# Narrow HGRN2 levels between the last projection blocks, and another order of maxima and copies in attention

### Which function is being tuned?

```python
h = rms_norm(x, norm_mix_w) * (1 + sc_m) + sh_m
z = h @ w_in
fq, fk, fv, ff, su, hq, hf, hi, hg = jnp.split(z, IN_OFFSETS, axis=-1)

# forgetting attention: 6 heads x 64, blocks of 128 queries
fox_log_f = jax.nn.log_sigmoid(ff + fox_f_bias)
cum = jnp.cumsum(log_f, axis=1)
logits = q @ k.T * scale + cum[queries] - cum[keys]     # causal
o_fox = softmax(logits) @ v

# HGRN2: 6 heads, 64 x 64 state, decay per key channel
b = jnp.cumsum(log_f, axis=2)
decay = exp(where(causal, b_t - b_s, -inf))
scores = einsum('bhtd,bhsd,bhtsd->bhts', q, k, decay)
o = scores @ v + (q * exp(b)) @ state
o_hgrn = rms_norm(o, norm_w) * silu(g)

mix = concat([rms_norm(o_fox), rms_norm(o_s5), o_hgrn]) @ w_out
```

### What does the change do?

The first key unit, then the turn of the forget gate, then the second key unit are issued; the cumulated gate is made there. Levels 0 to 4 of the HGRN2 scores stand between the remaining key units, with their results in PSUM banks 4 to 7 instead of 0 to 3; tiles are laid elsewhere for that. The log-sigmoid of the forget gate moves ahead, behind the first query unit. The table `pick16` is written before the last HGRN2 product instead of after it, and the first logits wait for ten HGRN2 activations instead of twelve. In pairs 0 to 11 both turned blocks have a bank each (4 and 5), VectorE copies the first and ScalarE the second, and the value product of the pair before runs in one piece after both turns; in pairs 12 to 23 it runs in one piece between the turns. VectorE takes both maxima of the next pair before the copies of this one. Renamed banks and regions are mostly left out below.

```diff
--- before.py
+++ after.py
@@ -176,110 +176,109 @@
-        idle16 = sb("idle16", 512, BF16)
+        decay16 = sb("decay16", T, BF16)
...
-        decay16 = ra[:, 7680:8192].bitcast(BF16)
-        qz = [cut(rc, 0, 2, T), cut(rb, 0, 2, T), cut(rb, 2048, 2, T)]
-        s_blk = cut(rb, 4096, len(HG_U), 4, 2 * BLK).rearrange("p u n (g t) -> p u n g t", g=2)
+        qz = [cut(ra, 6144 + 2048 * m, 2, T) for m in range(HG_M)]
+        s_blk = cut(rc, 0, len(HG_U), 4, 2 * BLK).rearrange("p u n (g t) -> p u n g t", g=2)
...
-        cum, cum_rest = ra[0:FOX_H, 8192:8192 + T], ra[0:FOX_H, 9216:9216 + T]
-        cum16 = ra[0:FOX_H, 10240:10752].bitcast(BF16)
-        HB_T, HB_S, HB_O = [4, 5, 6, 7, 4, 5], [0, 1, 2], [6, 7, 3, 4, 5, 0]
+        cum, cum_rest = rc[0:FOX_H, 1536:1536 + T], rc[0:FOX_H, 2560:2560 + T]
+        cum16 = rc[0:FOX_H, 3584:4096].bitcast(BF16)
+        HB_T, HB_S, HB_O = [0, 1, 2, 3, 0, 1], [4, 5, 6], [7, 2, 3, 0, 1, 4]
@@ -453,13 +452,12 @@
             pool.wait_ge(sem("s5_done"), 4)
             pool.memset(decay16[0:96], 0.0).then_inc(sem("decay_zero"), 1)
             pool.wait_ge(sem("decay_zero"), 1)
-            pool.wait_ge(sem("win_mm"), unit_range("fq")[-1] + 1)
             for m in range(HG_M):
-                if m == 1:
-                    pool.wait_ge(sem("win_mm"), len(UNITS))
                 for g in range(2):
                     pool.memset(qz[m][64 * (1 - g):64 * (2 - g), g], 0.0).then_inc(sem("hg_laid"), 1)
                     pool.wait_ge(sem("hg_laid"), 2 * m + g + 1)
+            pool.wait_ge(sem("win_mm"), len(UNITS))
+            pool.wait_ge(step("cum_done"), nth("cum_done"))
             pool.memset(rc[:, 2048:8192], 0.0).then_inc(sem("hg_laid"), 1)
             pool.wait_ge(sem("hg_laid"), 7)
             for u in range(len(HG_U)):
@@ -588,7 +586,13 @@
                                bank(4 + b).rearrange("p (m s c) -> p m s c", m=4, s=S5_L), ACT.Gelu_apprx_tanh).then_inc(sem("s5_gelu"), 1)
             act.wait_ge(step("s5_glu_mm"), nth("s5_glu_mm"))
             act.activation(s5_gate.rearrange("p s n -> p (s n)"), bank(4, 4), ACT.Sigmoid).then_inc(step("s5_gate"), 1)
-            take("fq", lambda w, b: [(fq[:, w[0], 512 * w[1]:512 * w[1] + 512], b, ACT.Copy, FOX_D ** -0.5)])
+            fq_out = lambda w, b: [(fq[:, w[0], 512 * w[1]:512 * w[1] + 512], b, ACT.Copy, FOX_D ** -0.5)]
+            take("fq", fq_out, slice(0, 1))
+            act.wait_ge(sem("flog"), 1)
+            for c, (f, src, sc, bias) in enumerate(((ACT.Abs, flog, 1.0, 0.0), (ACT.Exp, fln, -1.0, 0.0), (ACT.Ln, fln, 1.0, 1.0))):
+                act.activation(fln, src, f, scale=sc, bias=bias).then_inc(sem("fln"), 1)
+                act.wait_ge(sem("fln"), c + 1)
+            take("fq", fq_out, slice(1, None))
             act.wait_ge(sem("ev_dve"), evacuated("dve", unit_range("hf")[-1]))
             act.wait_ge(step("s5_o_tr"), nth("s5_o_tr"))
@@ -666,11 +665,14 @@
             def take_turned(u):
                 p, g = u // 2, u % 2
                 i = pairs[p][0]
-                if i < 4:
+                if i < 4 and g == 0:
                     return
                 act.wait_ge(sem("f_T"), u + 1)
                 if p >= 2:
                     act.wait_ge(sem("f_pv"), p - 1)
+                if i < 4:
+                    act.copy(probT[p % 2][g][:, 0:i + 1], bank(5)[:, 0:(i + 1) * P].rearrange("p (k q) -> p k q", q=P)).then_inc(sem("fT_act"), 1)
+                    return
                 act.copy(probT[p % 2][g][:, 4:i + 1], bank(5)[:, 0:(i - 3) * P].rearrange("p (k q) -> p k q", q=P)).then_inc(sem("fT_act"), 1)
             exps(0)
@@ -948,13 +950,14 @@
             dve.tensor_reduce(sssq, s5_sq, AX_X, ALU.add).then_inc(step("sssq"), 1)
             dve.wait_ge(step("srstd"), nth("srstd"))
             dve.tensor_tensor(s5_y, s5_y, b3(srstd, S5_W), ALU.mult).then_inc(step("s5_o"), 1)
+            dve.wait_ge(sem("fln"), 3)
+            dve.scalar_tensor_tensor(out=flog, in0=flog, scalar=0.0, in1=fln, op0=ALU.min, op1=ALU.subtract).then_inc(sem("flog"), 1)
             dve.wait_ge(step("s5_o_tr"), nth("s5_o_tr"))
             for b in range(4):
                 c, s0 = b // 2, 4 * (b % 2)
                 dve.tensor_copy(cS5[:, c].rearrange("p (j s) -> p s j", s=S5_L)[:, s0:s0 + 4],
                                 bank(4 + b).rearrange("p (s j) -> p s j", s=4)).then_inc(sem("s5_done"), 1)
-            take("fk", lambda w, b: [(fk[:, w[0], 512 * w[1]:512 * w[1] + 512], b)])
             def decayed(u, x):
                 m, r = HG_U[u]
@@ -997,10 +997,16 @@
                 link(dve.tensor_tensor(cum_rest, cum_rest, cum16, ALU.subtract))
                 dve.tensor_copy(lo, cum_rest).then_inc(step("cum_done"), 1)
+            fk_out = lambda w, b: [(fk[:, w[0], 512 * w[1]:512 * w[1] + 512], b)]
+            take("fk", fk_out, slice(0, 1))
+            cumulated()
+            take("fk", fk_out, slice(1, 2))
             for k in range(8):
+                if 1 <= k <= 4:
+                    take("fk", fk_out, slice(k + 1, k + 2))
                 for u, (m, r) in enumerate(HG_U):
                     dve.wait_ge(sem("hg_mm"), 6 * k + u + 1)
-                    b = bank((6 * k + u) % 4)
+                    b = bank(4 + (6 * k + u) % 4)
                     if k == 0:
                         dve.tensor_tensor(s_blk[:, u].rearrange("p n g t -> p (n g) t"), b.rearrange("p (a t) -> p a t", t=BLK)[:, 0:8],
                                           cst[:, C_DIAG:C_DIAG + BLK].unsqueeze(1).to_broadcast([P, 8, BLK]), ALU.mult).then_inc(sem("narrow_taken"), 1)
@@ -1021,8 +1027,6 @@
                         grown(k, u - 1)
                 if k:
                     grown(k, 5)
-                if k == 6:
-                    cumulated()
             dve.wait_ge(sem("hf_grown"), 7 * 6)
             for m in range(HG_M):
                 last = dve.tensor_copy(efin[:, m], hf[:, m, P - 1:T - P:P].unsqueeze(1).to_broadcast([P, HG_D, NT - 1]))
@@ -1037,15 +1041,14 @@
                 rs = slice(512 * r, 512 * r + 512)
                 dve.wait_ge(sem("hg_powers"), u + 1)
                 dve.tensor_tensor(cHg[:, m, rs], bank(HB_O[u]), hgate[:, m, rs], ALU.mult).then_inc(sem("hg_gated"), 1)
+            dve.wait_ge(sem("hg_gated"), len(HG_U))
+            dve.tensor_copy(pick16[0:96], cst[0:96, C_DIAG:C_DIAG + FOX_H].unsqueeze(2).to_broadcast([96, FOX_H, P])).then_inc(sem("mask16"), 1)
             for u, (m, r) in enumerate(HG_U):
                 rs = slice(512 * r, 512 * r + 512)
                 dve.wait_ge(sem("hg_powers"), 12 + u + 1)
                 dve.wait_ge(sem("hg_gated"), u + 1)
                 dve.tensor_tensor(cHg[:, m, rs], cHg[:, m, rs], hg_r[u], ALU.mult).then_inc(sem("cHg_ready"), 1)
-            dve.wait_ge(sem("hg_gated"), len(HG_U))
-            dve.tensor_copy(pick16[0:96], cst[0:96, C_DIAG:C_DIAG + FOX_H].unsqueeze(2).to_broadcast([96, FOX_H, P])).then_inc(sem("mask16"), 1)
             def maxima(u):
                 p, g = u // 2, u % 2
@@ -1061,6 +1064,8 @@
             def take_turned(u):
                 p, g = u // 2, u % 2
+                if p < 12 and g == 1:
+                    return
                 dve.wait_ge(sem("f_T"), u + 1)
                 if p >= 2:
                     dve.wait_ge(sem("f_pv"), p - 1)
@@ -1082,10 +1087,11 @@
             for p, (i, m) in enumerate(pairs):
                 for g in range(2):
                     inverse(2 * p + g)
-                for g in range(2):
-                    if p + 1 < len(pairs):
-                        maxima(2 * p + 2 + g)
-                    take_turned(2 * p + g)
+                if p + 1 < len(pairs):
+                    maxima(2 * p + 2)
+                    maxima(2 * p + 3)
+                take_turned(2 * p)
+                take_turned(2 * p + 1)
                 if i >= 1 and m == 1:
                     fox_take(i - 1)
                 if (i, m) == (5, 2):
@@ -1460,7 +1464,7 @@
                             b = slice(BLK * i, BLK * i + BLK)
                             ts = slice(512 * r + P * n + BLK * i, 512 * r + P * n + BLK * i + BLK)
                             q = qz[m][:, :, ts]
-                            o = bank(s % 4)[b, w * n:w * n + w]
+                            o = bank(4 + s % 4)[b, w * n:w * n + w]
                             if k == 0:
                                 mm = pe.matmul(o.rearrange("p (g t) -> p g t", g=2), hk[:, m, ts], q, start=True, stop=True)
                             else:
@@ -1522,18 +1526,23 @@
                                        qz[m][:, g, (4 * r + n) * P:(4 * r + n + 1) * P], start=False, stop=True, skip_group_check=True)
                 mm.then_inc(sem("hg_o_mm"), 1)
-            pe.wait_ge(sem("ev_dve"), evacuated("dve", len(UNITS) - 1))
-            pe.wait_ge(sem("ev_act"), evacuated("act", len(UNITS) - 1))
+            project("fk", slice(0, 1))
             pe.wait_ge(sem("s5_done"), 4)
-            for k in range(6):
```

(74 more changed lines are left out.)

### What does the profiler show before the change?

One profiled execution on the slowest core, in us unless ns is written; L12 is line 12 of the kernel. 1 busy time (PEld: TensorE's weight loads), 2 busy tenths in 40 slices (PEclk: granted clock), 3 DMA queues, 4 the chain that ended last, 5 costly groups with the idle time before them and its releaser, 6 DMA issues.

```text
span 1238.7 us, 15497 instructions
## 1 busy us (share of the span) xinstructions
PE 1044.2 (84%) x6100; PEld 546.7 (44%) x6100; DVE 453.2 (37%) x810; ACT 209.3 (17%) x388; POOL 123.8 (10%) x138
## 2 busy tenths in 40 slices
PE   3798999999999974777888999983689999999910
PEld 1685345454554433563455545542333333333300
DVE  5363111601102109966867332226111222222137
ACT  5200000020001320344464210110000000000002
POOL 1001100000000020201000021120100000000045
PEclk9798999999999995586999999995689999999965
DMA  9626730110110000007000000002977739647665
GB/s 387 238 69 203 205 120 1 51 52 1 51 52 0 1 1 3 2 2 309 32 1 1 1 34 34 35 28 67 423 307 261 295 122 363 243 164 283 225 227 214
DMA packets 47071, 158.11 MB, mean 128 GB/s; under 512 B 3178, under 2 KB 27770, under 8 KB 41507
## 3 DMA queue, kind: packets, MB, share of 16 engines
q1 hardware_dynamic: 32864, 98.09, 21.1%
q10 hardware_dynamic: 6628, 33.24, 7.0%
q0 software_dynamic: 7520, 25.95, 6.3%
HBM read 227.26 MB, written 21.23 MB: 201 GB/s over the span
## 4 chain that ended last, share of the span: by engine, by line
PE 77%; DVE 12%; issue 3%; DMA 3%; POOL 2%; ACT 2%; ACTq 0%; POOLq 0%; SPq 0%; DVEq 0%
PE psum L1362 17%; PE psum L1713 13%; PE psum L1643 9%; PE psum L1700 7%; PE psum L1358 7%; PE psum L1356 3%; PE psum L1572 2%; PE psum L1590 2%; PE psum L1688 2%; POOL region_a L514 2%; DMA region_d<-in_gate_up 2%; PE psum L1662 1%; PE psum L1324 1%; PE psum L1605 1%; PE psum L1576 1%
## 5 line engine op out<-in xcount | busy, mean ns | idle before, releaser
L1362 PE MATMUL psum<-region_b,region_c 128*128 128x512 f32 x480 | 209.5, 596 | 0.0
L1362 PEld LDWEIGHTS psum<-region_b,region_c 128*128 128x128 f32 x480 | 91.1, 191 | 113.4 <-issue 113.0
L1713 PE MATMUL psum<-region_d,region_c 128*64 128x512 f32 x384 | 87.5, 609 | 5.2 <-DMA region_d<-in_gate_up 5.2
L1713 PE MATMUL psum<-region_a,region_c 128*64 128x512 f32 x384 | 86.7, 604 | 2.3 <-ACT region_c L717 2.3
L1643 PE MATMUL psum<-region_c,region_d 128*128 128x512 f32 x192 | 86.8, 595 | 0.0
L1358 PE MATMUL psum<-region_c,region_b 128*128 128x384 f32 (+1 forms) x256 | 83.6, 489 | 0.0
L1236 DVE TENSOR_TENSOR region_d<-region_d,psum 128x256 f32<-128x256 f32 x24 | 10.1, 421 | 162.2 <-ACT region_d L727 162.2
L1358 PEld LDWEIGHTS psum<-region_c,region_b 128*128 128x128 f32 x256 | 48.5, 190 | 34.2 <-issue 0.2
L1230 DVE TENSOR_TENSOR region_c<-psum,region_e 128x1024 f32<-128x1024 f32 x24 | 29.4, 1225 | 71.4 <-PE psum L1700 71.4
L1643 PEld LDWEIGHTS psum<-region_c,region_d 128*128 128x128 f32 x192 | 35.9, 190 | 42.7 <-issue 42.7
L1713 PEld LDWEIGHTS psum<-region_d,region_c 128*64 128x64 f32 x384 | 27.3, 140 | 56.9 <-issue 56.9
(11 more groups left out here) (347 smaller groups left out, 1337.4 us busy)
## 6 DMA issues: line engine op xcount, KB each, us to landing
region_a<-in_gate_up SPq DMA_DIRECT2D x24, 2048.0 KB
region_d<-in_gate_up SPq DMA_DIRECT2D x24, 2048.0 KB
region_a<-in_down ACTq DMA_DIRECT2D x24, 1024.0 KB
region_d<-in_down ACTq DMA_DIRECT2D x24, 1024.0 KB
region_d<-in_ada_w SPq DMA_DIRECT2D x16, 1024.0 KB, 7.3
y_d<-region_c ACTq DMA_DIRECT2D x24, 512.0 KB, 2.8
region_c<-in_w_in SPq DMA_DIRECT2D x6, 1536.0 KB, 7.2
region_d<-in_x SPq DMA_DIRECT2D x4, 1024.0 KB, 10.4
```

Of the source, the lines that this page charges most:

```text
L1362: mm = pe.matmul(bank(u % WIN_BANKS), ring[:, k, m * P:(m + 1) * P], hT[:, k, 512 * h:512 * h + 512], start=(k == 0), stop=(k == KD - 1))
L1713: mm = pe.matmul(bank(j % 2)[SUB * c:SUB * c + SUB], rowT[j % 2][:, k, SUB * c:SUB * c + SUB], wgu[2 * (j % 2) + c][:, k], start=(k == 0), ...
```

### How fast was the old version?

| what | value |
|---|---|
| time, median of 3 executions | 1237.96 us |
| the profiled execution's own time | 1240.57 us |
| its span in the profile | 1238.7 us |
| TensorE (PE) busy | 1044.2 us, 84% |
| weight loads (PEld) busy | 546.7 us, 44% |
| VectorE (DVE) busy | 453.2 us, 37% |
| ScalarE (ACT) busy | 209.3 us, 17% |
| GpSimd (POOL) busy | 123.8 us, 10% |
| chain that ended last | PE 77%, DVE 12%, issue 3%, DMA 3% |

### Faster or slower?

Change in run time: -2.4%.

The changed kernel takes 1208.88 us (median of 4 executions, 1205.16 to 1210.82) against 1237.98 us before on the same chip: a ratio of 0.9761, 95% interval 0.9727 to 0.9794, 29 us less. It is faster, inside the range, but 12 us short of the forecast.

A forecast was written before the change was run, and what follows sets the result against it. TensorE alone sets the pace in the key units, then VectorE in the levels; the change overlaps them. Terms -27 - 7.5 - 2 - 3 - 4 + 3 = -40.5 us give 1197 us, range 1187 to 1214 us.

The forecast's parts named there:

- The start of level 4, forecast near 472 us: HGRN2 levels among key units: level 0 near 431 us, rounds about 10.4 us, level 4 near 472 instead of 499 us.
- the whole 27 us: Laying TensorE's key units and VectorE's levels over each other starts level 4 sooner: -27 us.
- The cumulated gate hidden, -7.5 us: Forget-gate sum on VectorE, 8.6 us behind the levels before, hidden under key units: another -7.5 us.
- the sooner start of attention, -2 us: Ahead of attention: sooner pick table and first logits shorten the 7.01 us that TensorE stands, by about 2 us.
- A later low clock that costs 3 us in the value products: Levels 5 to 7 leave TensorE as idle as before, so a later low clock may cost value products 3 us.
- Short pairs, -3 us: Short attention pairs: both turns need not wait for one copy, 0.47 us before a turn, 12 pairs: -3 us.
- Long pairs, -4 us: Long attention pairs: a third of TensorE's 0.98 us wait for an exponential goes, over 12 pairs: -4 us.
- The strongest way to no gain: Clock low from interleaved rounds until dense attention: key units +27 us, value products +10 us, 1238 us; same 0.03, slower 0.02.

### Why the prediction had the direction and the start of the levels right, and the total 12 us too low

**Main cause of the gain.** The changed kernel takes 1208.9 us instead of 1238.0 us, mainly because the stretch from the first key unit to the first row maxima of attention fell from 151.9 to 114.0 us. With the same preparation but all key units ahead of the levels that stretch takes 131.5 us and the kernel 1225.7 us. So the overlap of TensorE's key units with VectorE's levels gives 17.5 us of the 37.9 us. The other 20.4 us are work and waits that no longer stand in line. About half of them lie ahead of level 0: in the 11.4 us between the last key unit and level 0 VectorE used to be busy for 1.56 us, while query tiles were cleared and filled and the log-sigmoid was made, and with the preparation moved ahead level 0 follows the last key unit's copy by 0.6 us instead of 11.2 us. The other half lies behind level 4: the cumulated gate took 7.4 us of VectorE's instructions, and attention starts sooner. No run took the gate and the sooner start apart. The long attention pairs took back 14.3 us; with their order as it was before, and all else changed, the kernel takes 1194.4 us.

**The start of level 4, forecast near 472 us: right, with some luck.** Level 4 began at 472.0 us, where it had begun at 500.6 us. The forecast put level 0 near 431 us and took a round as a key unit of 6.9 us and 3.5 us of waiting for two emptied banks, 10.4 us. Level 0 began at 428.6 us, and three of the four rounds took 10.4, 10.0 and 9.7 us. TensorE was idle for only 0.3 to 0.7 us of each of these; the rest beside the key unit was the level's own matmuls, so the length was right and its second term was not a wait. The other round took 13.3 us, which used up the early start. In it the key unit needed 8.8 instead of 7.1 us, and TensorE stood 1.4 us in the middle of a level's matmuls; other kernels with the same levels stood 1.1 to 1.2 us there. The granted clock over the round was 0.87: it fell from its upper level, 2.4 GHz, to the lower for a while, behind that level of narrow matmuls. The Trainium skill, "TensorE: Matmul & The Clock Gate", Part 1, has the lower clock as the default state, which activity lifts; the trace agrees in so far as the clock was 1.00 in the rounds beside it and 0.53 in the levels of the kernel before, where TensorE was busy 28.9 of 49.3 us. The forecast also put the whole 27 us down to the overlap. Counted from the first key unit, level 4 starts 27.1 us sooner, of which 9.6 us are there with all key units ahead of the levels; the overlap itself gives 17.5 us.

**The cumulated gate hidden, -7.5 us, and the sooner start of attention, -2 us: about right.** From level 4 to the first maxima it took 64.6 us before (500.6 to 565.2) and 53.8 us after, 10.8 us less, of which 7.4 us were the gate's instructions on VectorE. From the last matmuls of the HGRN2 norms to the first maxima it is 6.3 us instead of 8.4 us.

**A later low clock that costs 3 us in the value products: wrong.** They took 24.1 us at a clock of 1.00, after 25.0 us at 0.88. The clock was down to 0.50 in level 5 (479.5 to 489.1 us), as forecast, but 0.85 over the wide levels behind it (489.1 to 495.3 us).

**Short pairs, -3 us: too small.** They took 36.7 instead of 42.0 us, -5.3 us; with the new attention order alone on the kernel before they took 33.2 us. The new order of the short pairs pays as a whole; no run took apart the two banks, the two engines, the order of the maxima and the undivided value products.

**Long pairs, -4 us: the step that failed.** The forecast held that TensorE's 0.98 us of waiting for the second exponential would shrink by a third, since its maximum no longer stood behind a copy. It saw that the copy would come later, and allowed for that only by taking a third of the wait. It also took the longest of these waits for all 12 pairs; in the trace of the kernel before they come to 7.5 us together. What it left out is ScalarE's order: the exponential stands behind ScalarE's copy of the second turned block. That copy needs the second turn, the second turn needs VectorE's copy of the first block, and this now comes after both maxima. The step from first to second turn grew from 1.99 to 2.99 us, and a pair of block 6 from 7.1 to 8.1 us. At the same time no value product was left for TensorE behind the second turn, so the wait ahead of the logits went from 0.76 to 1.57 us. Long pairs and their tail became 14.3 us longer (10.7 and 3.6 us) where -4 us were forecast, and that is more than the whole miss.

What the runs showed of it, for a pair of block 6, for the long pairs and their tail, and for the kernel as a whole:

| long pairs | first to second turn | second turn to logits | long pairs and tail | kernel |
|---|---|---|---|---|
| kernel before the change | 1.99 us | 2.53 us | 89.4 us | 1238.0 us |
| changed | 2.99 | 2.53 | 103.7 | 1208.9 |
| changed, products in two pieces | 2.99 | 2.52 | 99.3 | 1203.5 |
| changed, maxima and copies alternate | 2.55 | 2.55 | 93.8 | 1199.9 |
| changed, both put back | 1.99 | 2.52 | 89.3 | 1194.4 |
| changed, second exponential ahead of the copy | 2.99 | 0.88 | 87.1 | 1191.5 |

The last line settles the mechanism: with the maxima first and the products undivided as in the change, moving one exponential ahead of one copy in ScalarE's program took 17 us off. In the pairs read here ScalarE worked strictly in program order, with either order of the two instructions. The Trainium skill, "TensorE: Matmul & The Clock Gate", section "Architectural detail: the array is 16× 32×32, not 1× 128×128", says the same of ScalarE and VectorE, whose queues it calls strictly first in, first out; by that rule an operand that is ready early gains nothing while its reader stands behind a wait. The trace agrees: the maximum was there at 625.9 us and ScalarE free at 626.1 us, and the exponential began at 628.01 us. The attention order alone, on the kernel before, made it slower: 1245.4 against 1238.2 us.

A smaller part is the granted clock. It was 0.96 over the long pairs of the changed kernel and 0.90 in the tail, and 1.00 in both before. How much of the 14.3 us that is was not separated, but the trace with the value products split allows an estimate: there a pair whose steps have the same lengths took 9.0 us where its like in the changed kernel took 10.6 us (logits of 3.55 instead of 1.99 us), and the tail, at a clock of 1.00, 15.2 instead of 17.7 us. That makes 4 us for the clock in these two places and leaves about 10 us, most of them for the order.

The strongest way to no gain was forecast as a clock that falls in the interleaved rounds and stays low, with 1238 us in the end; its own terms (27 and 10 us on top of 1197 us) give 1234 us. The clock fell in one round of four, and came back within it.

### What carries over to other kernels?

When one engine's operation is moved ahead, follow what was behind it through every engine's program order until it meets the wait that was to shrink: here the maximum came sooner, but its reader waited behind a copy at the end of a longer chain. If two engines take turns at being the bottleneck in neighbouring stages, lay the stages over each other unit by unit, and let the unit be long enough for the other engine to keep busy (7 us of matmuls against 8 to 9 us of VectorE). A half of a product kept back as filler only moves a wait when another chain sets the length of the step: with it the wait ahead of the logits fell from 1.57 to 0.76 us and the one ahead of the second turn grew from 0.38 to 1.03 us.

### What did the runs show of the hardware that was not expected?

- The clock can fall in one execution and not in another on the same instructions. Five kernels are alike up to the long pairs. In all of them TensorE stood 1.1 to 1.4 us in the middle of one level's narrow matmuls, and the fifth key unit, right behind that level, took 8.83 us in two of them (the changed kernel and the one with the exponential moved) and 7.13 us in the three others. From the first key unit to the first maxima the two took 114.0 and 113.8 us, the three 112.0 to 112.1 us; against these the overlap is worth 19.4 us instead of 17.5 us.
- In the long pairs the wait ahead of the logits does not by itself tell whether the clock falls. It was 1.1 to 1.8 us in nearly all pairs of the changed kernel, where some pairs had logits of 2.47 and 3.55 us instead of 1.56 and 1.99 us. It was the same with maxima and copies alternating, where the clock stayed at 1.00. With the products in two pieces it was 0.55 to 0.98 us from the third pair on, and the clock still fell in one pair. Over the long pairs TensorE was idle for 20.6 of 86.0 us in the changed kernel, 18.7 of 84.1 us with the products in two pieces, 16.3 of 78.2 us with maxima and copies alternating, and 11.2 of 75.3 us before. What decides it stays open.
